# Transposing two query tiles from the buffers they are normed in, another deal of convolution taps over attention heads, and one Silu block moved behind a sampled softmax

## The diff under test

Tile 0 and the sample tile (`IN_PLACE`) are no longer stored to the scratch and loaded back: PE transposes them from the buffers in which they were normed and rotated, the sample tile at head 3 instead of head 4. The other tiles keep the round trip; the load for tile 1 is issued ahead of the keys of the second sampled stream. The 38 taps, before dealt by the weight (tile + 1) for each open head, which gives tiles 0 to 5 about 1.4, 4, 6, 8, 10 and 8.6 taps, are dealt as 4, 7, 6, 7, 8 and 6. On ScalarE, `swish(0)` comes behind `sample_exp` at head 56.

```diff
--- before.py
+++ after.py
@@ -149,6 +149,7 @@
 ROUNDS = HALVINGS + JOIN
 SAMPLE_RELUS = {0: (3,), 1: (4, 5), 2: (6,), 3: (7,)}
 CONV_HEADS = 45
+TILE_TAPS = (4, 7, 6, 7, 8, 6)
 
 
 LN_AT = (45, 48, 50, 56, 58, 59)
@@ -188,6 +189,11 @@
 NORMS = ALL[1:-1] + [SAMPLE, S // P - 1]
 LATE_QUERY = NT - 2
 QUERY_ORDER = [0, SAMPLE] + list(range(1, S // P))
+IN_PLACE = (0, SAMPLE)
+
+def stored(o):
+
+    return sum(NORMS[x] not in IN_PLACE for x in range(o % 3, o + 1, 3))
 
 def project_bank(c, t):
 
@@ -801,8 +807,8 @@
                 i = QUERY_ORDER[place]
                 r = rows_of(i)
                 o = NORMS.index(i)
-                sp.wait_ge(q_out[o % 3], 16 * (o // 3 + 1))
-                if place >= 2:
+                sp.wait_ge(q_out[o % 3], 16 * stored(o))
+                if place >= 4:
                     sp.wait_ge(qt_ps, place - 1)
                 sp.dma_start(q_ld[0:r, place % 2, :], q_scr[i, 0:r, :]).then_inc(q_in[place % 2], 16)
 
@@ -832,13 +838,12 @@
             sp.wait_ge(k_ready, 1)
             sp.dma_start(O["k_prompt"].rearrange("(t p) d -> p t d", p=P), k_tok[:, 0:SAMPLE, :]).then_inc(stores, 16)
             sp.dma_start(O["k_sample"], k_tok[0:SR, SAMPLE, :]).then_inc(stores, 16)
-            for o in range(LATE_QUERY):
+            for o in range(1, LATE_QUERY):
                 sp.wait_ge(q_ready, o + 1)
                 sp.dma_start(q_scr[NORMS[o], 0:rows_of(NORMS[o]), :], query_tile(o)[0]).then_inc(q_out[o % 3], 16)
-                if o == 1:
-                    load_queries(0)
-            for r in range(3):
-                sp.wait_ge(q_out[r], 16 * len(range(r, LATE_QUERY, 3)))
+            for o in range(LATE_QUERY - 3, LATE_QUERY):
+                sp.wait_ge(q_out[o % 3], 16 * stored(o))
+            sp.wait_ge(qt_ps, 1)
             sp.wait_ge(masks_ready, 2 + FIRST)
             sp.wait_ge(u_out, 32)
             sp.wait_ge(y_out, 16 * EARLY)
@@ -849,9 +854,8 @@
             sp.dma_start(y[:, 0:LATE, 0:S], y_scr[:, 0:LATE, :]).then_inc(y_back[1], 16)
             sp.wait_ge(kt_ps, 2)
             sp.wait_ge(stores, 16 * 4)
+            load_queries(2)
             load_keys(0, 1, pages_now[1])
-            load_queries(1)
-            load_queries(2)
             load_queries(3)
             load_queries(4)
             for pr in range(NS // 2):
@@ -1251,7 +1255,12 @@
 
             def query_transposes(i):
                 place = QUERY_ORDER.index(i)
-                pe.wait_ge(q_in[place % 2], 16 * (place // 2 + 1))
+                if i in IN_PLACE:
+                    pe.wait_ge(q_ready, NORMS.index(i) + 1)
+                    source = query_tile(NORMS.index(i))[0]
+                else:
+                    pe.wait_ge(q_in[place % 2], 16 * (place // 2))
+                    source = q_ld[:, place % 2, :]
                 if i == SAMPLE:
                     pe.wait_ge(qt_lo, 1)
                 elif i == 1:
@@ -1269,7 +1278,7 @@
                     pe.wait_ge(proj_evac, BASE[4] + S // P)
                 r = rows_of(i)
                 for j in range(4):
-                    mm = pe.transpose(ps[:, query_bank(i), j * P:j * P + r], q_ld[0:r, place % 2, j * P:(j + 1) * P], ident[0:r, 0:r])
+                    mm = pe.transpose(ps[:, query_bank(i), j * P:j * P + r], source[0:r, j * P:(j + 1) * P], ident[0:r, 0:r])
                 mm.then_inc(qt_ps, 1)
 
             def new_index_keys():
@@ -1648,7 +1657,7 @@
                     sample_values(VALUES_AT.index(n))
                 if n - 2 in VALUES_AT:
                     sample_outputs(VALUES_AT.index(n - 2))
-                if n == 4:
+                if n == 3:
                     query_transposes(SAMPLE)
                 if n in QUERIES_AT:
                     query_transposes(QUERIES_AT[n])
@@ -2143,13 +2152,12 @@
                     layer_norm_step(3)
                 if n >= 2 and n - 2 < NA:
                     take_weights(n - 2)
+                if n in SAMPLE_AT:
+                    if n == SAMPLE_AT[0]:
+                        act.wait_ge(q_out[2], 16 * stored(LATE_QUERY + 1))
+                    sample_exp(SAMPLE_AT.index(n))
                 if n == SAMPLE_AT[3]:
                     swish(0)
-                if n in SAMPLE_AT:
-                    if n == SAMPLE_AT[0]:
-                        for r in range(3):
-                            act.wait_ge(q_out[r], 48)
-                    sample_exp(SAMPLE_AT.index(n))
                 if n < NA:
                     if n % NH == 0 and n >= 2 * NH:
                         act.wait_ge(o_ready, n // NH - 1)
@@ -2158,11 +2166,9 @@
                     square_query(LATE_QUERY + 1)
                 if n == 1:
                     take_keys(S - P, S)
-                if n == 2:
-                    store_query(LATE_QUERY)
                 if n == 4:
                     store_query(LATE_QUERY + 1)
-                if n == 5:
+                if n == 4:
                     take_queries(SAMPLE)
                 if n - 1 in QUERIES_AT and QUERIES_AT[n - 1] not in (2, 3, 4):
                     take_queries(QUERIES_AT[n - 1])
@@ -2835,7 +2841,8 @@
 
             fill = [(conv_taps, q, q + 1) for q in range(QI_TAPS[9], CT * W)]
             filled = 0
-            weight = [n // NH + 1 if 2 <= n < CONV_HEADS and (n % NH != LOWS_AT[n // NH] or n // NH == 5) else 0
+            open_heads = [n for n in range(2, CONV_HEADS) if n % NH != LOWS_AT[n // NH] or n // NH == 5]
+            weight = [TILE_TAPS[n // NH] * 840 // sum(m // NH == n // NH for m in open_heads) if n in open_heads else 0
                       for n in range(NA)]
             def sample_queries():
```

## The program it belongs to

```python
def conv_mixer(u, past_u, dw_w, dw_b, ln_g, ln_b):       # group A, 512 channels, width 31
    full = jnp.concatenate([past_u, u], axis=1)
    y = lax.conv_general_dilated(full, dw_w[:, None, :], ...) + dw_b
    y = jax.nn.silu(layer_norm(y, ln_g, ln_b))
    return y, full[:, -(CONV_WIDTH - 1):]

# group B: q = rope_partial(rms_norm(q), pos), 8 heads of 64 on 4 key heads
def sparse_attend(q, k_sel, v_sel, valid):                # the indexer's top 256 keys
    s = jnp.einsum('btgrd,btkgd->btgrk', qg, k_sel) * (HEAD_DIM ** -0.5)
    s = jnp.where(valid[:, :, None, None, :], s, -jnp.inf)
    p = jax.nn.softmax(s, axis=-1)
    return jnp.einsum('btgrk,btkgd->btgrd', p, v_sel)

def merge_and_ffn(x, conv_out, attn_out, w_out, ffn_norm_g, w_gate, w_up, w_down):
    x = x + jnp.einsum('bte,ed->btd', jnp.concatenate([conv_out, attn_out], axis=-1), w_out)
    h = rms_norm(x, ffn_norm_g)
    f = jax.nn.silu(jnp.einsum('btd,df->btf', h, w_gate)) * jnp.einsum('btd,df->btf', h, w_up)
    return x + jnp.einsum('btf,fd->btd', f, w_down)
```

## The kernel as it stood

| | |
|---|---|
| median of three runs | 1539.83 us (1539.67 to 1541.04) |
| the profiled execution: its own time, its span | 1542.65 us, 1540.9 us |
| PE, DVE, ACT, POOL busy, share of the span | 94%, 77%, 43%, 52% |
| mean granted clock of PE | 0.977 |
| where the change acts | the heads, from about 457 us to 681 us of the span |
| PE waits, 440 to 680 us: for the sampled exponentials (L2103) | 10.1 us in 4 waits, the longest 5.7 |
| PE waits, 440 to 680 us: for `q_ld` | 5.1 us, one wait |

### One profiled run, no edit

How to read it: one execution, slowest core, us unless ns; L and a number is a source line. 1 busy time by engine, 2 the same in 40 slices (tenths; PEclk the granted TensorE clock), 3 DMA queues, 4 the chain that set the end, 5 groups by cost and what they waited for, 6 DMA issues and landing times.

```text
span 1540.9 us, 30534 instructions
## 1 busy us (share of the span) xinstructions
PE 1450.6 (94%) x10161; PEld 1337.6 (87%) x10161; DVE 1189.9 (77%) x2244; ACT 667.5 (43%) x1261; POOL 798.6 (52%) x920
## 2 busy tenths in 40 slices
PE   4999998899996888899999999999999999999999
PEld 4998776646875678799998999999998999999999
DVE  6799989999986887553587777677889776777775
ACT  4200147856444655642243443443444434434432
POOL 3633211050257842036256666676678666776673
PEclk9999999989995999999999999999999999999999
DMA  7303100120144442133023223333223333332222
GB/s 220 90 28 100 47 28 15 28 83 14 57 160 133 124 117 83 55 127 120 8 69 110 82 82 101 97 99 105 90 83 97 98 113 110 99 108 89 82 82 72
DMA packets 97217, 135.01 MB, mean 88 GB/s; under 512 B 15233, under 2 KB 51329, under 8 KB 96991
## 3 DMA queue, kind: packets, MB, share of 16 engines
q1 hardware_dynamic: 95522, 133.00, 27.5%
q10 hardware_dynamic: 1605, 0.87, 0.2%
HBM read 121.17 MB, written 13.02 MB: 87 GB/s over the span
## 4 chain that ended last, share of the span: by engine, by line
PE 60%; POOL 15%; issue 14%; DVE 6%; ACT 3%; DMA 1%; POOLq 0%; DVEq 0%; ACTq 0%; SPq 0%
PE ps L1178 16%; PE ps L1179 16%; PE ps L1180 16%; POOL w_lo L1139 14%; PE ps L1501 3%; PE ps L1489 2%; PE ps L1424 1%; PE ps L1435 1%; PE ps L1473 1%; DVE y L2477 1%; PE ps L1474 1%; ACT rl L1923 1%; PE ps L1579 1%; PE ps L1623 1%; DVE qi_tok L2539 1%
## 5 line engine op out<-in xcount | busy, mean ns | idle before, releaser
L1178 PE MATMUL ps<-hi_t,w_hi 128*128 128x272 f32 (+4 forms) x1672 | 497.3, 297 | 3.0 <-POOL w_lo L1139 2.6
L1180 PE MATMUL ps<-hi_t,w_lo 128*128 128x272 f32 (+4 forms) x1672 | 495.5, 296 | 0.0
L1179 PE MATMUL ps<-lo_t,w_hi 128*128 128x272 f32 (+4 forms) x1672 | 495.5, 296 | 0.0
L1178 PEld LDWEIGHTS ps<-hi_t,w_hi 128*128 128x128 f32 (+1 forms) x1672 | 314.6, 188 | 5.1 <-POOL w_lo L1139 3.0
L1179 PEld LDWEIGHTS ps<-lo_t,w_hi 128*128 128x128 f32 (+1 forms) x1672 | 314.5, 188 | 0.7
L1180 PEld LDWEIGHTS ps<-hi_t,w_lo 128*128 128x128 f32 (+1 forms) x1672 | 314.4, 188 | 0.6
L1139 POOL TENSOR_TENSOR w_lo<-w_raw,w_hi 128x256 fp32r<-128x256 f32 x264 | 201.4, 785 | 151.5 <-ACT w_hi L2208 150.2
L1139 POOL TENSOR_TENSOR w_lo<-raw_up,w_hi 128x256 fp32r<-128x256 f32 x264 | 217.2, 845 | 112.8 <-ACT w_hi L2208 112.7
L1178 PE MATMUL ps<-f_hi,w_hi 128*128 128x272 f32 x704 | 206.2, 293 | 8.6 <-DVE x L3086 7.7
L1179 PE MATMUL ps<-f_lo,w_hi 128*128 128x272 f32 x704 | 203.6, 289 | 0.0
L1180 PE MATMUL ps<-f_hi,w_lo 128*128 128x272 f32 x704 | 202.9, 288 | 0.0
(11 more groups left out here) (363 smaller groups left out, 2811.0 us busy)
## 6 DMA issues: line engine op xcount, KB each, us to landing
raw_up<-in_w_up SPq DMA_DIRECT2D x88, 256.0 KB, 3.0
w_raw<-in_w_gate SPq DMA_DIRECT2D x88, 256.0 KB, 2.8
w_f<-in_w_down SPq DMA_DIRECT2D x88, 256.0 KB, 2.9
w_raw<-in_w_in SPq DMA_DIRECT2D x16, 512.0 KB, 3.6
kt_b<-in_cache_kt SPq DMA_DIRECT2D x48, 128.0 KB, 2.3
v_b<-in_cache_v SPq DMA_DIRECT2D x48, 128.0 KB, 2.4
x<-in_x_t SPq DMA_DIRECT2D x8, 544.0 KB, 7.7
w_raw<-in_w_u SPq DMA_DIRECT2D x8, 512.0 KB, 3.8
```

Of the source, the lines that this page charges most:

```text
L1178: pe.matmul(out, a_hi, b_hi, start=first, stop=False)
L1179: pe.matmul(out, a_hi, b_lo, start=False, stop=False)
L1180: return pe.matmul(out, a_lo, b_hi, start=False, stop=last)
```

## Expected

The stretch of heads was taken as bound by the loop between PE, VectorE and ScalarE, no single engine; minus 4.6, 1 and 3.5, plus 1.5, sum to minus 7.6, giving 1532.2 us, range 1527.5 to 1536.6.

## Measured

Faster: a run takes 0.74% less time than it did.

The changed kernel took 1529.78 us (1526.40 to 1536.58, seven runs) beside 1540.91 us for the kernel before (1539.67 to 1545.71, seven runs): a ratio of 0.9926 with an interval of 0.9909 to 0.9944, so 11.4 us less, with 8.6 to 14.0 inside the interval. Measured once more, against other runs of the kernel before, the ratio was 0.9940 (0.9916 to 0.9963), 9.2 us less (5.7 to 12.9). The time lies in the forecast range of 1527.5 to 1536.6 and 2.4 us under the forecast of 1532.2.

What follows compares the result with a forecast made beforehand.

Steps and rivals of the forecast that it cites:

- both waits of PE: PE standing 5.66 us for the sampled exponential at head 56 and 5.07 us for the sample queries' round trip through HBM.
- the number of taps moved: Two and a half more taps in the sample-query wait, three more in tile 1, 4.6 fewer in tiles 4 and 5.
- The Silu, forecast minus 4.6: Head 56: with the Silu behind, the sampled exponential starts 5.0 us earlier; only 0.4 given back, so minus 4.6 us.
- The sample queries, forecast minus 1: PE's 5.07 us round-trip wait goes, but two and a half more taps of 1.27 us fill it: about minus 1.
- Tile 1, forecast plus 1.5: Three more taps where VectorE is busy 12.24 of 20 us, which hides most but not all: plus 1.5 us.
- Tiles 4 and 5, forecast minus 3.5: They lose 4.6 taps, some 5.8 us of VectorE; about 60% of that shows: minus 3.5 us.
- The clock, forecast as nothing: PE's clock of 0.67 between 480 and 500 us may come back sooner; nothing counted for it.
- The forecast's way to the other side: Taps in tiles 0 and 1 delay masks, PE's clock stays low, late tiles not tap-bound: 1541 us; slower given 0.04.

## Afterwards

### Why the prediction was right, and too small by a sixth to a third

The forecast was 7.6 us less; 11.4 were measured (8.6 to 14.0), and 9.2 (5.7 to 12.9) the second time. The direction held, and both waits of PE went as forecast. The cost in tile 1, the number of taps moved, and the zero put down for the clock did not hold.

**Main cause.** The gain has two halves of about 5 us. With the Silu block alone moved behind the sampled exponential the kernel took 1534.32 us beside 1540.19, a ratio of 0.9966 and 5.2 us less. Its cause is PE's wait for the sampled exponential, which fell from 5.66 to 0.53 us. With the other two parts and the Silu left in front the ratio was 0.9968, 4.9 us less. Of those two, the transposes in place gave 4.0 us alone and the new deal of taps 3.1 alone. Together they gave 4.9 (2.9 to 6.9) and not 7.1; the totals hardly tell these apart, but the masks of the first heads show the overlap (below).

Below, a head is placed by the start of its mask on VectorE, counted from the mask of head 0.

**The Silu, forecast minus 4.6.** The step was that the exponential starts 5.0 us earlier and that ScalarE's debt of the same length is nearly hidden behind PE's own work. Shown: PE's wait at head 56 fell from 5.66 to 0.53 us, and PE stood for 0.56 us when it met ScalarE again. The interval between the masks of heads 55 and 56 fell from 15.41 to 9.40 or 9.41 us in every kernel that had the move and stayed at 15.41 in every one that had not; 0.9 came back by head 63, where 0.4 was forecast, so 5.1 net. The term was too small by half a microsecond, and what outweighed the larger debt is the clock: from PE's first score matmul behind the wait to the mask it took 2.08 us before and 1.21 after, and that matmul itself 0.77 us before and 0.47 after. The masks of heads 55 and 56 in the kernel before, then in the changed one:

```profile
628.15 1.15 DVE L2770 CUSTOM_DVE_ANT_0 sm<-ps,mneg,hk 128x896 f32<-128x896 f32 x1 [1.52 <-PE ps L1474]
...
643.56 1.28 DVE L2770 CUSTOM_DVE_ANT_0 sm<-ps,mneg,hk 128x1024 f32<-128x1024 f32 x1 [8.65 <-PE ps L1474]
```
```profile
627.95 1.15 DVE L2776 CUSTOM_DVE_ANT_0 sm<-ps,mneg,hk 128x896 f32<-128x896 f32 x1 [1.52 <-PE ps L1483]
...
637.36 1.28 DVE L2776 CUSTOM_DVE_ANT_0 sm<-ps,mneg,hk 128x1024 f32<-128x1024 f32 x1 [2.65 <-PE ps L1483]
```

The windows of the kernel before and of the changed one over the same 10 us (the granted clock is the third number from the end):

```profile
640.00:650.00 10.00, 8.19 (x42) 6.68 (x43) 4.93 (x10) 5.00 (x8) 0.00 (x0) 0.73 0.23 68
```
```profile
640.00:650.00 10.00, 8.65 (x65) 7.51 (x64) 5.83 (x14) 8.15 (x12) 3.69 (x3) 1.00 0.22 65
```

**The sample queries, forecast minus 1.** The step was that the wait of 5.07 us goes but that the new deal puts two and a half taps in its place. The size held to the tenth: head 7 came 0.97 and 0.99 us earlier with both, and 4.03 us earlier with the transposes in place and the old deal. So 3.0 us of the gain were spent on taps there and then, and had to come back later. The count was a little off: the forecast took the shares of 1.4 and 4 taps as they are, but the program deals whole taps, two before and four after, so two more (1.28 and 1.69 us in the trace). Where the wait was left in place, the same two taps moved head 7 by only 0.16 us: this is the overlap.

**Tile 1, forecast plus 1.5.** This was the term with the wrong size. Three taps more are some 4 us of work for VectorE, and between heads 7 and 15 the two executions of the changed kernel lost 0.0 and 0.5 us against the kernel before. The two kernels with transposes in place and the old deal won 0.1 and 0.9 us there, so the taps cost 0.1 to 1.4 us. That VectorE's idle time (7.8 of 20 us in the kernel before) took the rest is likely, but no run separates it.

**Tiles 4 and 5, forecast minus 3.5.** From head 32 to head 45 the two executions of the changed kernel won 3.4 and 3.1 us, as forecast, though the whole taps taken away are four and not 4.6. One profile alone is weak evidence: the kernel with only the Silu moved has the same program as before in this stretch and lost 2.2 us there, at a granted clock of 0.72 from 580 to 590 us. All eight together are better: against the kernel before, the other three with the old deal lost 0.7 to 2.2 us in this stretch, and the four with the new one won 1.5 to 3.4, without overlap; the means are 3.8 us apart.

**The clock, forecast as nothing.** It isn't nothing, but it also isn't steady. For 480 to 500 us, the stretch that the forecast named with 0.67 in the kernel before, the two executions of the changed kernel had 0.76 and 0.71, and the kernel with only the Silu moved, with the program of before there, 0.87; so no gain of the change is shown there. Two executions of the same changed kernel were 5.0 us apart between heads 0 and 63, and parted where the granted clock differed (0.74 against full from 500 to 510 us, 0.83 against full from 590 to 600). In the slower one heads 16 to 32 cost 2.6 us more than before, in the faster one 1.0 less. That is also why the first profile alone gave 1.3 us for the two parts together up to head 55, where their own measurement gave 4.9 and two further profiles 6.4. By stretches, as differences to the kernel before in us:

| stretch | forecast | slower execution | faster execution |
|---|---|---|---|
| to head 7: wait at the sample queries, against taps | -1 | -0.97 | -0.99 |
| heads 7 to 16: tile 1 | +1.5 | +0.34 | +0.56 |
| heads 16 to 32 | 0 | +2.62 | -1.04 |
| heads 32 to 45: tiles 4 and 5 | -3.5 | -3.35 | -3.11 |
| heads 45 to 55: no taps left | 0 | +0.02 | -1.78 |
| heads 55 to 63: the Silu | -4.6 | -5.12 | -5.10 |
| sum | -7.6 | -6.46 | -11.46 |

The 1.8 us from head 45 to 55 need not be the change's: the kernel with only the Silu moved won 2.0 there with the program of before. These are single executions, so it is in part luck that the sum of the faster one comes so near the measured 11.4.

A hint comes from the mean granted clock of the recorded executions. It was 0.979 for the kernel before (44 executions) and 0.978 to 0.979 for the three kernels that keep the Silu in front (34), with the transposes, the deal or both. It was 0.980 to 0.983 for the kernels with the Silu moved (31). So the move of the Silu shows in the clock and the other two parts don't. Whether they still carry a part of the gain in single stretches stays open.

The forecast's way to the other side, early taps that keep the clock low for longer, was seen in the slower execution (head 32 came 2.0 us later, with the clock at 0.74 from 500 to 510 us), but the late heads won more than that back. Whether the pool engine slowed the taps was tested by no run.

**Was the new deal needed?** With the transposes in place and the Silu moved but the old deal of taps the kernel was 11.1 us faster than before, against 11.4 and 9.2 with the new deal. Alone the deal gave 3.1 us: its early taps lie in PE's wait for the round trip (head 7 only 0.16 us later for two taps more), and 1.5 us were won from head 32 to 45; the rest lies inside the spread. Once that wait is gone, the same taps cost 3.0 us at head 7 and win about as much later (3.8 us from head 32 to 45, by the means above). The runs don't tell the two deals apart; measured beside each other, the old deal was 2.0 us faster by the medians, inside the spread.

### What to carry to other kernels

Where one engine's in-order program puts work for later ahead of a result for which another engine stands, exchange the two, and count what the debt meets: here 5.1 us of Silu and table loads disappeared behind PE's own work but for 0.9 us. A gap that is about to be closed should not be filled as well: filling a wait and removing it are two ways to the same 3 us here, and they don't add. And where executions of one kernel lie further apart than the effect, time parts of the change from a common point of the trace (here the first head), and take a second profile before a stretch is blamed.

### What the runs showed of the hardware

- The wait of TensorE at head 56 cost more than its length. In each of the four kernels profiled with the wait of about 5.7 us at head 56, a stretch of 10 us around or behind it had a granted clock of 0.66 to 0.78 (between its levels of 1.2 and 2.4 GHz), and in all four profiles without the wait the clock there was full. This made 0.9 us of the 6.0 gained at that head (6.01 us of interval less 5.13 of wait). The wait of 5.07 us for the sample queries cost less than its length: 4.0 us, as VectorE was busy for a part of it.
- The granted clock of a stretch differs between executions of one program (0.74 and full from 500 to 510 us), and the time with it, by 5 us in all over the heads. The Trainium skill (TensorE: Matmul & The Clock Gate, Part 1) says of the slow matmuls at the start of a kernel that their number varies from run to run of the same kernel; the two executions of the changed kernel show such a variation in its middle.
- A switch between Exp and Silu on ScalarE cost the 1.28 us of its table load, with 0.02 us on either side of it.
